# Gate columns of a bidirectional mLSTM layer: a tile of their own, or 32 more columns of the first value products

### What does this kernel compute?

```python
p = h @ W_in                      # h: modulated RMSNorm of the tokens
# branch A, per head and direction: mLSTM matrix memory with chunks of 128 tokens
g = (p[..., OFF_G:OFF_O] + g_b).reshape(bsz, t, 4, M_HEADS).transpose(2, 0, 3, 1)
ig = (g[0], g[2])                                            # input gates, forward and backward
lf = (jax.nn.log_sigmoid(g[1]), jax.nn.log_sigmoid(g[3]))    # log forget gates
b = jnp.cumsum(fc, axis=-1)                                  # running sums of lf along the scan
dmat = b[..., :, None] - b[..., None, :] + ic[..., None, :]
m_t = jnp.maximum(inter, jnp.max(dmat, axis=-1))             # stabilising running maximum
w = jnp.exp(dmat - m_t[..., None])
# branch B: gated short convolution; merge; output projection; then a gated MLP with a 3x3 convolution
y_c = (bg * conv3(cg * xin)) @ w_c_out
```

### What does the change do?

The tile `gates` is no longer a product of its own. `v` of head 0 comes first in the heads, ahead of `k`, and its ten products have 288 moving columns: 256 of the values of heads 0 and 1, and 32 of the gates. So the gates come out with tokens in partitions, and ScalarE copies them from each part's bank into a table of 128 x 320 (`gates`), two small copies a part. The chain then works on 128 x 160 tables (8 heads x 10 chunks x 2 directions); sums within a chunk are made by TensorE with triangular matrices, sums over chunks by one scan. Only the window still goes through rows of 64 x 256.

The chain is no longer threaded through j = 4 to `mgc` 7. It stands at fixed places of head 0: masks at `v` part 4, logs behind `v` part 9, sums and peak at `k` part 1, window maxima at `k` part 2, arguments at `q`, columns and the weighted values of head 0 at `o`. TensorE has five small steps there, each with a wait: `turn_masks` behind `v` part 5, `gate_sums` behind `k` part 1, `turn_peak` behind `k` part 2, `spread_peak` behind `q`, `turn_rows` (4 transposes now) behind `o`. `turn(0)` stands behind part 0 of `k` of head 1. GpSimd fetches and fills the masks behind the last `wc`; from j = 4 on it makes every second low part until `v` of head 0, and all three of the value and gate tiles. SP sends the broadcast of head 0's rows behind the load of `k` of head 2 (before: `q` of head 1).

```diff
@@ order of the heads, steps
+        values = [("v", part) for part in range(PARTS["v"])]
...
-        if g % 2 == 0:
-            order += [("v", part) for part in range(PARTS["v"])]
+        if g == 0:
+            order = values + order
+        elif g % 2 == 0:
+            order += values
...
+STEPS = {0: {}, 1: {("k", 0): ("turn -1",), ("k", 2): ("outer -1",), ("q", 0): ("out0 -1", "out1 -1", "norm -1")},
+         2: {("k", 0): ("turn_h -2",), **EVEN}}
...
+BROADCAST[TILE["k", 2]] = 0
@@ who makes the low parts
-    if TILE["c", GATES_AT] <= n < TILE["k", 0]:
-        return n % 3 != 0
-    if TILE["k", 0] <= n < TILE["mgm", 3]:
+    if TILE["v", 0] <= n < TILE["mgm", 3]:
         return True
     return n == TILE["c", 0] or n > TILE["b", 0] and n % 2 == 0
@@ TensorE
-                if j == GATES_AT:
-                    for part in range(3):
...
-                        project("gates", pair(h_hi, h_lo, sl), sl.stop - sl.start, part=part)
...
+            def gate_sums():
+
+                pe.wait_ge(logs_ready, 1)
+                for q in range(2):
+                    for b in range(NB):
+                        nc.tensor.transpose(ps[0:64, B_S, (NB * q + b) * P:(NB * q + b + 1) * P], pad[:, q, b, :], ident[:, :])
+                half = H * NCH
+                mm(ps[:, B_G, 0:2 * half], ones[:, :], g_sum, start=True, stop=False)
+                for d, tri in enumerate((behind, ahead)):
+                    ins = mm(ps[:, B_G, d * half:(d + 1) * half], tri, g_l[:, d * half:(d + 1) * half], start=False, stop=d == 1)
+                ins.then_inc(row_sums, 1)
...
+                        two = [w[:, n % WS:n % WS + 2, k, :] for w in (w_hi, w_lo)] if g else [vg_hi[:, k, :], vg_lo[:, k, :]]
+                        ins = products(bank(e, 2 * P if g else 2 * P + 32), ([h[:, k, c0:c0 + P] for h in (h_hi, h_lo)], two),
...
+                if (kind, g, part) == ("v", 0, 5):
+                    turn_masks()
+                if (kind, g) == ("k", 0) and part:
+                    {1: gate_sums, 2: turn_peak}[part]()
+                elif (kind, g) in (("q", 0), ("o", 0)):
+                    {"q": spread_peak, "o": turn_rows}[kind]()
@@ ScalarE
+            def gate_logs():
+
+                act.wait_ge(row_abs, 1)
+                fn(g_e, g_e, ACT.Exp).then_inc(row_exp, 1)
+                act.wait_ge(row_exp, 1)
+                fn(g_s, g_e, ACT.Ln, bias=1.0).then_inc(row_ln, 1)
+                fn(g_u, g_e, ACT.Identity, bias=1.0).then_inc(row_ln, 1)
...
+                        for d in range(2):
+                            slot = (7 - part if part < NL else 17 - part, part if part >= NL else (part - 2) % NL)[d]
+                            nc.scalar.copy(gates[:, :, d, :, slot], src[:, :, d, :])
@@ VectorE
+            def gate_peak():
+
+                step = chain.step
+                dve.wait_ge(row_sums, 1)
+                step(vec.tensor_tensor(g_e, g_i, ps[:, B_G, 0:2 * H * NCH], ALU.add))
+                vec.tensor_reduce(peak.rearrange("p (d r) -> p d r", r=32)[:, :, 0:H], by_slot[0], AX_X,
+                                  ALU.max).then_inc(peak_ready, 1)
...
+                if (kind, g, part) == ("k", 0, 1):
+                    gate_peak()
+                if (kind, g, part) == ("k", 0, 2):
+                    window_maxima()
+                if (kind, g) == ("q", 0):
+                    gate_arguments()
+                if (kind, g) == ("o", 0):
+                    gate_columns()
+                    weighted_values(0)
```

### What does the profiler show before the change?

How to read it: one execution, slowest core, us unless ns; L and a number is a source line. 1 busy time by engine, 2 the same in 40 slices (tenths; PEclk the granted TensorE clock), 3 DMA queues, 4 the chain that set the end, 5 groups by cost and what they waited for, 6 DMA issues and landing times.

```text
span 806.1 us, 17200 instructions; the slowest of 8 cores (797.9 to 806.1 us)
## 1 busy us (share of the span) xinstructions
PE 744.1 (92%) x5500; PEld 704.7 (87%) x5500; DVE 540.6 (67%) x1027; ACT 430.5 (53%) x889; POOL 393.2 (49%) x376
## 2 busy tenths in 40 slices
PE   3788999778999999999999999999898978999995
PEld 3688989768999899999899889989898958999994
DVE  3477836896135567546854586457566788999996
ACT  4577745242437465645656365547444425666653
POOL 0025345868831343233350355034454557887873
PEclk9679999899999999999999999999999969999998
DMA  8996344325563943444473534342456444888850
GB/s 239 294 241 224 112 124 153 109 107 178 162 123 115 77 159 93 144 71 114 134 129 86 126 105 111 101 117 94 157 140 223 135 183 171 264 277 260 277 191 28
DMA packets 37848, 123.93 MB, mean 154 GB/s; under 512 B 4496, under 2 KB 8752, under 8 KB 37760
## 3 DMA queue, kind: packets, MB, share of 16 engines
q1 hardware_dynamic: 37168, 120.83, 51.9%
q0 software_dynamic: 528, 1.97, 1.0%
q10 hardware_dynamic: 64, 0.03, 0.0%
HBM read 122.25 MB, written 0.56 MB: 152 GB/s over the span
## 4 chain that ended last, share of the span: by engine, by line
PE 58%; DVE 17%; issue 12%; DMA 4%; POOL 4%; ACT 3%; DVEq 1%; SPq 0%; ACTq 0%; POOLq 0%
PE ps L517 16%; PE ps L519 15%; PE ps L518 15%; DMA w_raw<-in_wts 4%; PE ps L672 4%; POOL w_lo L1663 3%; DVE f_lo L1142 3%; DVE cv_a L1582 2%; ACT w_hi L837 1%; PE ps L683 1%; DVE cv_b L1582 1%; DVE w_lo L1142 1%; PE ps L587 1%; PE ps L656 1%; PE ps L684 1%
## 5 line engine op out<-in xcount | busy, mean ns | idle before, releaser
L1663 POOL TENSOR_TENSOR w_lo<-w_raw,w_hi 128x256 fp32r<-128x256 f32 x284 | 260.1, 948 | 264.3 <-ACT w_hi L837 264.0
L517 PE MATMUL ps<-h_hi,w_hi 128*128 128x256 f32 (+2 forms) x664 | 212.2, 320 | 11.3 <-POOL w_lo L1663 11.0
L518 PE MATMUL ps<-h_lo,w_hi 128*128 128x256 f32 (+2 forms) x664 | 207.2, 312 | 0.0
L519 PE MATMUL ps<-h_hi,w_lo 128*128 128x256 f32 (+2 forms) x664 | 207.1, 312 | 0.0
L517 PEld LDWEIGHTS ps<-h_hi,w_hi 128*128 128x128 f32 x664 | 129.6, 195 | 18.6 <-issue 12.1
L837 ACT CAST w_hi<-w_raw 128x1024 fp32r<-128x1024 f32 x113 | 117.5, 1046 | 41.0 <-DMA w_raw<-in_wts 28.3
L519 PEld LDWEIGHTS ps<-h_hi,w_lo 128*128 128x128 f32 x664 | 129.2, 195 | 6.3
L518 PEld LDWEIGHTS ps<-h_lo,w_hi 128*128 128x128 f32 x664 | 129.2, 195 | 6.2
L517 PE MATMUL ps<-w_hi,h_hi 128*128 128x256 f32 x320 | 90.4, 283 | 0.0
L1142 DVE TENSOR_TENSOR w_lo<-w_raw,w_hi 128x1024 fp32r<-128x1024 f32 x42 | 55.9, 1333 | 51.0 <-ACT w_hi L837 49.8
L519 PE MATMUL ps<-w_hi,h_lo 128*128 128x256 f32 x320 | 89.9, 281 | 0.0
(11 more groups left out here) (264 smaller groups left out, 1695.1 us busy)
## 6 DMA issues: line engine op xcount, KB each, us to landing
w_raw<-in_wts SPq DMA_DIRECT2D x179, 512.0 KB, 4.8
f_raw<-in_wts SPq DMA_DIRECT2D x32, 512.0 KB, 4.9
x_in<-in_x SPq DMA_DIRECT2D x4, 512.0 KB, 8.6
x_in<-in_x SPq DMA_DIRECT2D x1, 2048.0 KB, 13.8
m_bc<-m_rows SPq DMA_DIRECT2D x16, 128.0 KB, 10.3
a_bc<-a_rows SPq DMA_DIRECT2D x16, 128.0 KB, 13.6
x_in<-in_ctx SPq DMA_DIRECT2D x1, 1024.0 KB, 6.3
x_win<-in_x POOLq DMA_DIRECT2D x1, 1024.0 KB, 10.4
```

What stands on the lines that cost most here:

```text
L517: mm(dst, s_hi, m_hi, start=first, stop=False)
L518: mm(dst, s_hi, m_lo, start=False, stop=False)
L519: return mm(dst, s_lo, m_hi, start=False, stop=last)
L1663: ins = gp.tensor_tensor(slots(n)[1][:, part], raw(n)[:, part], slots(n)[0][:, part].bitcast(F32), ALU.subtract)
```

### How fast was the old version?

| | before |
|---|---|
| median of 3 runs | 807.06 us (806.82 to 808.3) |
| profiled execution: time | 807.65 us |
| profiled execution: span of its slowest core (core 0) | 806.1 us, 1.55 us less than its time |
| spans of the other cores | 797.9 to 804.0 us |
| TensorE busy | 744.1 us (92%) |
| VectorE, ScalarE, GpSimd busy | 540.6, 430.5, 393.2 us |
| mean granted TensorE clock | 0.959 of full speed (core 0) |

### What was predicted before the run?

TensorE works for most of the span, so only matmul time or its stalls move the end. Removed 35.8 minus added 19.2 gives 16.6 less than 807.65: 791.05, or 790.5 as a median; range 782 to 801.

### Faster or slower?

Change in run time: -1.6%.

The changed kernel took 794.3 us (792.55 to 794.79, four runs) against 806.94 us before; the ratio is 0.9836 (0.9817 to 0.9854). The prediction said 790.5 with 782 to 801: the direction and the range held, the gain came out at 12.6 us instead of 16.6.

What follows compares the result with a forecast made beforehand.

Steps and rivals of the forecast that it cites:

- The stall: From `c` of j = 4 to `turn_rows`: 21.0 us of stall and slow clock saved, bounds 12 and 21.
- the gate rows: Stage before the heads: VectorE's gate instructions delay its low parts and the bank reads, and so make TensorE's 21.0 us loss.
- The slower rival: Stage before the heads: GpSimd's pieces meeting VectorE's instructions make the idle time, which stays; 811.5 us if all stays; chance 0.04.
- The start: Ahead of head 0's first value product: the gate columns' load and low part come late, 2.0 us, bounds 0 and 5.
- The columns: Value products of head 0: 32 more moving columns in ten parts of 24 matmuls add 3.5 us.
- The small steps: TensorE in head 0: six more transposes and four more little products add 1.4 us (1.2 to 2).
- The chain on VectorE: From `gate_sums` to `k_ready`: 24 us of VectorE against 14.9 of TensorE's work, a 9.1 us wait ahead of `turn(0)`.
- the seven terms of the list: VectorE from `gate_sums`: peak, maxima, convolution of k, arguments, q and products, columns, weighted values; 22.0 to 28.2 us.
- The rival that priced all of the chain so: VectorE in head 0: prices beside GpSimd throughout, wait 13.3, other additions dearer too; 802.5 us; chance 0.18.
- The rival in which the chain hides: Head 0: everything at its lower bound, wait 7.1, gate columns loaded in time, clock holds; 783 us; chance 0.14.
- The clock behind the wait: TensorE behind the wait ahead of `turn(0)`: a lower clock costs 2.7 us, taken once (0 to twice).
- The logs' cover: Behind `v` part 9: about nine us of logs lie under `k` parts 0 and 1, 11.29 us; costed at nothing.

Runs made afterwards that it cites:

- all four edits: Changed kernel with turn(0) behind part 1 of `k`, head 0's weighted values behind the products, raw buffers shifted, head 1's broadcast behind `o` of head 2; 787.66 us.

### Why was the prediction right, and where its sizes were off?

**The gates' product**: 14.1, as read.

**The stall.** Predicted 21.0, measured 101.0 − 81.5 = 19.4 on the mean core. Of the terms that came out worse than forecast this is the largest: the step "without stalls it is 80.2" assumed every product at its best. On core 1 a wait of 0.6 for a low part and products a few hundredths longer remain. The reason given, the gate rows, holds for 14.5 to 17.4, though not by VectorE's queue alone, as GpSimd's slower pieces show. That GpSimd's old share was harmless was wrong by the rest, 2.1 to 5.0, and the expectation that VectorE would choke on more low parts missed as well. The slower rival, in which the stall stays, is refuted by the first row after.

**The start**: 2.0 predicted, with its cause; 2.4 on the mean core, and another buffer takes 2.0 of it away. What the sum lacked is the clock behind it. Two cores of the kernel after, over the same six value parts:

```profile
core 0: us, PE busy (x) PEld busy (x) DVE busy (x) ACT busy (x) POOL busy (x), PEclk, DMA share, GB/s
183.54:202.80 19.26, 19.26 (x144) 19.09 (x145) 3.50 (x10) 10.66 (x40) 6.49 (x14) 1.00 0.61 191
```

```profile
core 2: us, PE busy (x) PEld busy (x) DVE busy (x) ACT busy (x) POOL busy (x), PEclk, DMA share, GB/s
180.49:201.27 20.78, 20.78 (x144) 20.61 (x144) 3.50 (x10) 10.66 (x40) 6.48 (x14) 0.92 0.50 176
```

Four of the eight cores took 20.8 instead of 19.3, 1.5 us each, 0.8 on the mean; the heads of these four average 393.0 us, those of the others 391.4. In the run with all four edits, where TensorE pauses 0.4 us, all eight took 19.3.

**The columns**: 3.5 predicted, 10 × (3.21 − 2.85) = 3.6.

**The small steps** were the next: 1.4 predicted. The distances between starts on core 1 are 0.48 (masks), 1.08 (sums), 0.03, 0.36 and 0.39, together 2.3, and the three products behind such a step ran 0.1 to 0.2 longer each, 0.5 together: 2.8. I counted the matmuls and not the change of work around them.

**The chain on VectorE.** From the start of `gate_sums` (230.04) to `k_ready` (254.21) 24.2 us, with 24 taken. That it meets so closely is partly luck: the first 1.4 us are `gate_sums` and a rest of earlier work, which no term held, and the seven terms of the list took 22.8, near their lower sum. The cover was 16.8 us and not 14.9, because the small steps and the products behind them were dearer, so the wait is 7.6, not 9.1. Prices lay between the two lists: a table instruction took 0.32 or 0.33 with GpSimd at rest, and 0.68 with two inputs beside it. The rule that the prediction weighed (the Trainium skill, "GPSIMD Engine Reference", section "8. Key points") is borne out: 0.68 became 0.33 when GpSimd rested. An input from PSUM did not pay: in the kernel after, `z_t` (one input from PSUM, 128x256, medians of all cores) took 0.42 beside GpSimd and 0.41 without, `q_t` (both from SBUF) 0.96 and 0.41. The rival that priced all of the chain so was too dear, since GpSimd rests for 13.7 of the 24.2 us. The rival in which the chain hides had this wait nearly right (7.1), but it let the clock hold and the gate columns load in time, and neither happened.

**The clock behind the wait**: 2.7 predicted; 3.73 − 1.91 and 6.69 − 5.65 make 2.9 on core 1, and 2.7 on the mean core, where the product takes 6.50.

**The logs' cover** held but for 0.5 us. "Two more table loads" was wrong: there are four in the kernel before and four after; the two have moved. The Trainium skill's page "ScalarE: Activation LUTs", section "What ACT_TABLE_LOAD costs", gives 2.66 us for a switch with its drain; here 1.32 passed between the cast's end and the exponential's start, and the measurement decides.

**The sum.** On the mean core: 3.6 + 2.8 + 0.5 + 7.6 + 2.7 + 0.8 = 18.0 of the 18.9 us that the heads grew; 0.9 is not assigned, where the heads of single cores lie 2 to 3 us apart in either kernel. Against 16.6 the 13.4 are less by 1.6 for the stall, 1.1 for the small steps (the 0.3 of the four transposes that stay was counted), 1.3 for the clock at the start and the late logs, 0.4 for the start and the columns, and 0.9 unassigned; they are more by 1.5 for the wait and 0.5 for `turn_h(0)`, which was in time. That the time fell so near the forecast owes something to these misses of either sign.

**What the experiments add**: the wait ahead of `turn(0)` is not a loose 7.6 us that a later place returns. All four edits took its 7.6 us, the 2.7 of slow clock, 2.0 of the start and the 0.8 of clock behind it away, 13.1 together, and gave 476.1 − 469.9 = 6.2. On the mean core about as much as is missing, 7.5, came back further on: waits of 2.2 us at the outputs of head 0, 2.6 at `turn_h(0)` and 0.2 at `turn(1)`, and 2.5 by which the outputs and the product behind `turn_h(0)` ran longer. VectorE's row from `gate_sums` to `turn_h(0)` in that run:

```profile
226.00:277.00 51.00, 46.45 (x293) 41.80 (x292) 38.69 (x76) 23.06 (x52) 18.81 (x19) 0.97 0.55 79
```

38.69 of 51 us are busy. Of the idle 12.3, 6.3 are waits for the tanh (1.9), the broadcast (2.55) and the norm (0.9 and 1.0); the others are gaps of less than half a microsecond each. Whether work moved off VectorE there would give more wasn't tried.

### What carries over to other kernels?

Moving a serial chain into another stage is priced by the cover there, and by what stands behind it in the same queue: the chain's 24 us did not fit under 17 us of TensorE's work, and a later consumer passed about half of the lateness on. The engine named at a wait may be the second cause, or be slowed by the first: change its share and the suspected chain one at a time, and read the stage in all four combinations. A short pause of TensorE is to be priced with the clock behind it, here up to 1.5 us for a pause of 2 us.

### What was not expected of the hardware?

After a pause of 1.9 to 3.2 us ahead of the values some cores kept the clock and others lost 1.5 us (the kernel after), and the length of the pause doesn't sort them: 1.91 and 3.03 us went without loss, 1.95 and 2.05 with it. What does was not found.
